# Weight-block sums built in 88 small transfers tied to slabs, and two tiles normed together

## What was changed

The four sums of an FFN are built in 11 parts of 128 rows (256 KB each) in place of 4 parts of 352 rows, so in 88 transfers in place of 32. The order of transfers is given by `sum_step`: a part is copied, the next is copied, and then copies and additions alternate. Transfer i is issued only when transfer i - 2 has landed, and only when VectorE has gone past a given slab: the first FFN's 88 behind slabs 2 to 12 and 14 to 28, the second's behind slabs 46 to 77 (the first mixer), the third's behind slabs 86 to 137, and the fourth's behind slabs 174 to 205 (the second mixer). A down slab that reads sums waits for the parts that it reads, no longer for all. The load of `positions` moves from the first FFN's down stage to its gate stage, and the angles are computed after 44 transfers in place of 32 old ones. At the end of each FFN, the norm of token tile 1 is applied together with that of tile 0, one slab earlier.

```diff
--- before.py
+++ after.py
@@ -65,8 +65,8 @@
 SUMMED = tuple(j for j, d in enumerate(DOWN) if d[0] in (P5, P6, P3, P7))
 T1, T2, T3, T4 = range(4)
 TURNED_BLOCKS = {P5: T1, P6: T2, P7: T3, P4: T4}
-PARTS = 4
-PART = KH * P // PARTS
+PARTS = KH
+SUM_STEPS = 4 * 2 * PARTS
 
 S_FFN = KF + len(DOWN)
 S_MIX = 40
@@ -578,14 +578,15 @@
                     gate_up(n0 + j, gu, layer, j, 0)
                 for c in range(2, KF):
                     gate_and_up(n0 + c, gu, layer, c)
+                    if c == 4 and layer + f == 0:
+                        sp.dma_start(positions_in[:, :], positions[0, :].partition_broadcast(P)).then_inc(pos_in.sem, 16)
                     if c == 12 and layer + f == 0:
                         for t in range(NB):
                             sp.dma_start(xt[:, t, :], token_tile(x_in, t)).then_inc(xt_in[t].sem, 16)
                 for j, (r, k0, kk) in enumerate(DOWN):
                     if r in TURNED_BLOCKS:
-                        if k0 == 0:
-                            for i in range(PARTS):
-                                sp.wait_ge(blocks_summed[i].sem, 16 * (8 * u + 2 * TURNED_BLOCKS[r] + 2))
+                        for k in range(k0, k0 + kk):
+                            sp.wait_ge(blocks_summed[k].sem, 16 * (8 * u + 2 * TURNED_BLOCKS[r] + 2))
                         src = tsum[u][TURNED_BLOCKS[r]].rearrange("(k p) n -> p k n", p=P)[:, k0:k0 + kk, :]
                     else:
                         low_rows, right = {P1: (0, 0), P2: (KH, 0), P3: (KH, HALF)}[r]
@@ -594,8 +595,6 @@
                     if j == 4:
                         sp.wait_ge(hid_f.sem, hid_f.val(layer, 22 * f + 22))
                         rows(layer, 2 * f)
-                        if layer == 0 and f == 0:
-                            sp.dma_start(positions_in[:, :], positions[0, :].partition_broadcast(P)).then_inc(pos_in.sem, 16)
 
             first = tiles(gu1, 0)
             xT_k = xT.rearrange("(k p) t -> p k t", p=P)
@@ -847,7 +846,6 @@
                         act.activation(lut[:, :], ident[:, 0:1], ACT.Sqrt)
                     if j == 20:
                         root(L, 0)
-                    if j == 21:
                         root(L, 1)
                 if L == NORMS - 1:
                     root(L, 2)
@@ -1043,38 +1041,46 @@
                     then(G.tensor_tensor(an, an, part, ALU.add))
                 then(G.tensor_scalar(an, an, 3.1415925, -3.1415925, ALU.min, ALU.max), angles_ready)
 
-            def block_sums(layer, f):
+            def sum_step(i):
+
+                t, m = divmod(i, 2 * PARTS)
+                if m < 2:
+                    return t, m, 0
+                if m % 2 == 0:
+                    return t, m // 2 - 1, 1
+                return (t, (m + 1) // 2, 0) if m < 2 * PARTS - 1 else (t, PARTS - 1, 1)
+
+            def block_sum(layer, f, i, slab):
 
                 u = 2 * layer + f
                 w = (down1, down2)[f][layer]
-                for i in range(PARTS):
-                    rows_ = slice(PART * i, PART * i + PART)
-                    lower = slice(KH * P + PART * i, KH * P + PART * i + PART)
-                    for t in (T1, T2, T3, T4):
-                        begin = {T1: w[rows_, HALF:D], T2: tsum[u][T1, rows_, :], T3: w[rows_, HALF:D], T4: tsum[u][T2, rows_, :]}[t]
-                        add = {T1: w[rows_, 0:HALF], T2: w[lower, HALF:D], T3: w[lower, HALF:D], T4: w[lower, 0:HALF]}[t]
-                        yield i, t, tsum[u][t, rows_, :], begin, add
-
-            def sum_blocks_of(layer, f):
-
-                u = 2 * layer + f
-                steps = list(block_sums(layer, f))
-                for t in (T1, T2, T3, T4):
-                    for i, t_, out_, begin, add in steps:
-                        if t_ == t:
-                            if 8 * u + 2 * t:
-                                pool.wait_ge(blocks_summed[i].sem, 16 * (8 * u + 2 * t))
-                            G.dma_start(out_, begin).then_inc(blocks_summed[i].sem, 16)
-                    for i, t_, out_, begin, add in steps:
-                        if t_ == t:
-                            pool.wait_ge(blocks_summed[i].sem, 16 * (8 * u + 2 * t + 1))
-                            G.dma_start(out_, add, accum_op=ALU.add).then_inc(blocks_summed[i].sem, 16)
-
-            pool.wait_ge(w_lo.sem, 8)
-            sum_blocks_of(0, 0)
+                t, k, adds = sum_step(i)
+                upper, lower = slice(P * k, P * k + P), slice(P * (KH + k), P * (KH + k) + P)
+                pool.wait_ge(w_lo.sem, 2 * slab)
+                if i > 1:
+                    t_, k_, adds_ = sum_step(i - 2)
+                    pool.wait_ge(blocks_summed[k_].sem, 16 * (8 * u + 2 * t_ + adds_ + 1))
+                if 8 * u + 2 * t + adds:
+                    pool.wait_ge(blocks_summed[k].sem, 16 * (8 * u + 2 * t + adds))
+                to = tsum[u][t, upper, :]
+                if adds:
+                    src = {T1: w[upper, 0:HALF], T2: w[lower, HALF:D], T3: w[lower, HALF:D], T4: w[lower, 0:HALF]}[t]
+                    G.dma_start(to, src, accum_op=ALU.add).then_inc(blocks_summed[k].sem, 16)
+                else:
+                    src = {T1: w[upper, HALF:D], T2: tsum[u][T1, upper, :], T3: w[upper, HALF:D], T4: tsum[u][T2, upper, :]}[t]
+                    G.dma_start(to, src).then_inc(blocks_summed[k].sem, 16)
+
+            for i in range(44):
+                block_sum(0, 0, i, 2 + i // 4)
             angles()
-            for layer, f in ((0, 1), (1, 0), (1, 1)):
-                sum_blocks_of(layer, f)
+            for i in range(44, SUM_STEPS):
+                block_sum(0, 0, i, 14 + (i - 44) // 3)
+            for i in range(SUM_STEPS):
+                block_sum(0, 1, i, 46 + i * 32 // SUM_STEPS)
+            for i in range(SUM_STEPS):
+                block_sum(1, 0, i, 86 + i // 4 if i < 80 else 130 + i - 80)
+            for i in range(SUM_STEPS):
+                block_sum(1, 1, i, 174 + i * 32 // SUM_STEPS)
 
 
         @block.vector
@@ -1378,11 +1384,11 @@
                     operand_low(layer, f, j)
                     if j - 2 in ENDS:
                         residual(layer, f, ENDS.index(j - 2))
-                    if j in (20, 21):
-                        if j == 20:
-                            dve.wait_ge(rows_in_.sem, 32 * (L + 1))
-                        scale(L, j - 20)
-                        finish(L, j - 20)
+                    if j == 20:
+                        dve.wait_ge(rows_in_.sem, 32 * (L + 1))
+                        for t in range(2):
+                            scale(L, t)
+                            finish(L, t)
                 if L < NORMS - 1:
                     low(L + 1, 0)
                     low(L + 1, 1)
```

## The program it belongs to

```python
def swiglu(x, w_gu, w_down):
    g, u = jnp.split(x @ w_gu, 2, axis=-1)
    return (jax.nn.silu(g) * u) @ w_down

for l in range(DEPTH):                                   # DEPTH = 2
    x = layer_norm(ALPHA * x + 0.5 * swiglu(x, ffn1_w_gu[l], ffn1_w_down[l]), ln_w[l, 0], ln_b[l, 0])
    mix = hybrid_mixer(x, positions, w_in[l], ...)       # attention, mLSTM, short convolution
    x = layer_norm(ALPHA * x + mix, ln_w[l, 1], ln_b[l, 1])
    x = layer_norm(ALPHA * x + 0.5 * swiglu(x, ffn2_w_gu[l], ffn2_w_down[l]), ln_w[l, 2], ln_b[l, 2])
```

## The kernel as it stood

| | before |
|---|---|
| time, median of 3 runs | 2328.89 us |
| the profiled execution's own time | 2343.26 us |
| its span | 2341.5 us |
| TensorE matmul busy | 2275.1 us, 97% |
| TensorE weight load busy | 2047.8 us, 87% |
| VectorE busy | 1742.4 us, 74% |
| ScalarE busy | 1072.1 us, 46% |
| GpSimd busy | 122.0 us, 5% |
| queue of SyncE's loads | 278.95 MB, 38.4% of 16 DMA engines' span |
| queue of GpSimd's transfers | 92.28 MB, 18.0% of 16 DMA engines' span |

### One profiled run, no edit

How to read it: one execution, slowest core, us unless ns; L and a number is a source line. 1 busy time by engine, 2 the same in 40 slices (tenths; PEclk the granted TensorE clock), 3 DMA queues, 4 the chain that set the end, 5 groups by cost and what they waited for, 6 DMA issues and landing times. The chain is left out here.

```text
span 2341.5 us, 35042 instructions
## 1 busy us (share of the span) xinstructions
PE 2275.1 (97%) x14152; PEld 2047.8 (87%) x14152; DVE 1742.4 (74%) x2414; ACT 1072.1 (46%) x1577; POOL 122.0 (5%) x144
## 2 busy tenths in 40 slices
PE   8897997999999989999999999999999999999998
PEld 8897876888888879999889998888888888999986
DVE  7786886645555469888989888866455555988898
ACT  5443552433443335445554445534344432544554
POOL 0111221111111100000000000000000000000000
PEclk9998998999999999999999999999999999999999
DMA  6999589988889873335633335552232234233364
GB/s 195 234 238 207 177 252 269 238 203 217 225 205 231 224 201 91 109 103 163 197 110 100 109 109 185 180 150 91 86 104 88 84 108 144 74 108 109 109 216 148
DMA packets 343952, 373.98 MB, mean 160 GB/s; under 512 B 16464, under 2 KB 260208, under 8 KB 343280
## 3 DMA queue, kind: packets, MB, share of 16 engines
q1 hardware_dynamic: 312528, 278.95, 38.4%
q0 software_dynamic: 30720, 92.28, 18.0%
q10 hardware_dynamic: 544, 0.52, 0.1%
HBM read 365.39 MB, written 98.58 MB: 198 GB/s over the span
## 5 line engine op out<-in xcount | busy, mean ns | idle before, releaser
L1090 DVE TENSOR_TENSOR wl<-raw,wh 128x1024 fp32r<-128x1024 f32 (+2 forms) x357 | 387.6, 1126 | 259.5 <-ACT wh L693 258.9
L693 ACT ACTIVATE wh<-raw 128x1024 fp32r<-128x1024 f32 (+2 forms) x357 | 332.1, 975 | 186.1 <-PE main L1969 55.7
L1755 PE MATMUL main<-xh,wh 128*128 128x512 f32 x848 | 334.4, 394 | 0.0
L1757 PE MATMUL main<-xl,wh 128*128 128x512 f32 x848 | 330.4, 390 | 0.0
L1756 PE MATMUL main<-xh,wl 128*128 128x512 f32 x848 | 330.2, 389 | 0.0
L1909 PE MATMUL main<-sum_hi,wh 128*128 128x256 f32 x640 | 182.5, 285 | 18.0 <-ACT p5c L818 18.0
L780 ACT ACTIVATE wh<-tw 128x1024 fp32r<-128x1024 f32 x80 | 84.9, 1061 | 250.5 <-PE main L1911 116.9
L1757 PEld LDWEIGHTS main<-xl,wh 128*128 128x128 f32 x848 | 159.2, 188 | 33.8
L1967 PE MATMUL main<-wh,ah 128*128 128x512 f32 x440 | 173.3, 394 | 15.5 <-DVE al L1278 15.1
L1755 PEld LDWEIGHTS main<-xh,wh 128*128 128x128 f32 x848 | 159.2, 188 | 33.1 <-issue 0.3
L1756 PEld LDWEIGHTS main<-xh,wl 128*128 128x128 f32 x848 | 159.3, 188 | 31.9
(11 more groups left out here) (316 smaller groups left out, 5758.8 us busy)
## 6 DMA issues: line engine op xcount, KB each, us to landing
raw<-gu SPq DMA_DIRECT2D x326, 256.0 KB, 4.2
tsum<-down POOLq DMA_DIRECT2D x96, 704.0 KB, 8.1
raw<-w_in SPq DMA_DIRECT2D x100, 512.0 KB, 4.9
raw<-tsum SPq DMA_DIRECT2D x72, 512.0 KB, 4.5
raw<-down SPq DMA_DIRECT2D x60, 512.0 KB, 4.1
tsum<-tsum POOLq DMA_DIRECT2D x32, 704.0 KB, 11.0
raw<-w_branch SPq DMA_DIRECT2D x24, 512.0 KB, 5.3
raw<-tsum SPq DMA_DIRECT2D x32, 256.0 KB, 2.8
```

The costliest lines, as they stand in the source:

```text
L693: ins = act.activation(put(wh[block_of(g)]), get(raw[slot]), ACT.Copy)
L1090: ins = V.tensor_tensor(put(wl[b]), get(raw[slot]), f32(put(wh[b])), ALU.subtract)
L1755: T.matmul(out, hi, rh(k), start=k == 0, stop=False)
L1757: ins = T.matmul(out, hi, rl(k), start=False, stop=k == kk - 1)
```

## Expected

TensorE, 97% busy, was taken to bound nearly every stage. Waits of 39.4 us, clock 9 and norms some 2 made 50 us at most; less 20 left about 30: 2299 us, range 2280 to 2322, faster 0.87.

## Timing with the edit

Change in run time: -1.3%.

The changed kernel takes 2296.65 us (median of 4 runs, 2294.8 to 2300.14) against 2328.17 us (median of 4 runs of the kernel before beside it). The ratio is 0.9865, 95% interval 0.9847 to 0.9883: 31.5 us or 1.4% faster.

The account below looks back on a forecast made before the run.

Parts of the forecast that it names:

- TensorE is busy nearly always, so the change wins what it waits for behind late loads; these waits go: First gate stage 18.0 us, down stages 15.1, first mixer's end 6.3: most of these 39.4 us of TensorE's waits go.
- The clock gives back 9 us, 3 us behind each of three waits: After three long gaps of TensorE the clock ran at 0.50; about 3 us lost at each, 9 us together.
- 50 us at most, less 20: Whole kernel: waits, clock and norms win 50 us at most; 20 us taken off, which leaves about 30.
- An ordinary run has less to win than the profiled one: Whole kernel: the profiled execution is 14 us longer than the median, so an ordinary run probably has less to win.
- The second FFN's gate stage, at 0.9 of the DMA engines, will show small waits: There a quarter of the sums, 105 us in some 200, raises the DMA share from 0.37 to about 0.9.
- The strongest opposite case: First and second FFN: gate loads late by 1.5 us in each of 22 slabs, 66 us, giving 2345 us; slower 0.08.
- Bursts of four 704 KB transfers are what the loads waited behind: At TensorE's three named waits, bursts of four 704 KB sum transfers stood in the same DMA engines as the late loads.
- Spreading the transfers and freeing the first down stage is part of the gain: Sum transfers are spread and most of the first down stage left free of them; no separate size given.
- The common norm saves some 2 us: Norming two tiles together may save some 2 of the 5.0 us that the transposes waited.

## Looking back

### Why the gain came as forecast, and which terms were mis-sized

**The cause.** The kernel before lost its time because loads of weight slabs landed late, and they landed late behind copies from one sum to another, of 704 KB each, issued three within 1.9 us, with a fourth some 7 us later. Four such bursts met stages in which TensorE has no slack and cost it waits of 6.0, 12.0, 12.0 and 6.3 us. Letting only two of these copies be in flight, with nothing else changed, took the time to 0.9906 of before (0.9874 to 0.9939), and no wait of 6 us or more was left but that of the kernel's start. A load of a gate slab took up to 23.1 us to land in the kernel before, 13.1 us with two copies in flight and 8.5 us in the changed kernel. Two windows of the kernel before, at the end of one of the 12 us waits and behind it, show what such a wait costs (TensorE's busy time and matmuls come first after the length; the third column from the end is the granted clock):

```profile
200.00:210.00 10.00, 0.00 (x0) 0.03 (x1) 1.88 (x2) 2.17 (x4) 0.96 (x1) 0.60 0.87 174
210.00:220.00 10.00, 9.99 (x63) 10.00 (x64) 8.73 (x12) 4.27 (x7) 0.94 (x1) 0.72 0.73 107
```

No matmul in the first 10 us, and 63 in the next 10 where 83.5 is the rate at full clock: 2.5 us more are lost after the wait is over, at a clock that spent part of the time at 1.2 GHz. The Trainium skill, "TensorE: Matmul & The Clock Gate", section "What's actually happening", says that the default state is throttled and activity releases the throttle; the trace agrees, as the clock was 0.60 while TensorE stood still and 0.72 in the 10 us after.

**Each step of the prediction:**

- *TensorE is busy nearly always, so the change wins what it waits for behind late loads; these waits go.* Right. Waits of 39.4 us were named (18.0, 15.1 and 6.3) and 33.6 of them went; 5.8 us stayed, and those go with the common norm, since with the norms of the two token tiles one slab apart again 0.3 us stayed.
- *The clock gives back 9 us, 3 us behind each of three waits.* Right in the sum: TensorE is busy 10.2 us less with the same matmuls. But it was four waits and not three. Behind the one of 6.0 us the clock was 0.50 too, with 24 matmuls from 115 to 120 us, and behind the one of 6.3 us it was 0.60 (839.7 to 844.7 us). Shared among the four, 10.2 us are 2.6 us each.
- *50 us at most, less 20.* The profiled span fell by 47.6 us, 37.4 of waits and 10.2 of clock. The 20 us taken off were given two reasons, and one of them made up 16 of them: the profiled execution had that much more to lose than an ordinary run. The other, new waits in the second FFN, came to nothing. That the forecast of 2299 us lies 2 us from the 2296.65 us measured is partly luck.
- *An ordinary run has less to win than the profiled one.* Right: its gain was 31.5 us. The profiled execution of the kernel before was 14 to 15 us over its median, and the changed kernel's (2295.70 us) was 1 us under its own.
- *The second FFN's gate stage, at 0.9 of the DMA engines, will show small waits.* Wrong. The share came to 0.79, and TensorE did not wait once from 814 to 1020 us. The third FFN's transfers took longer than the 200 us put for them: 36 of the 88 fell in the 100 us of the window. The strongest opposite case, 1.5 us lost in every gate slab at a share of 0.9, fell too, and the kernel before already had the stretch that answers it, in the first gate stage:

```profile
120.00:180.00 60.00, 60.00 (x502) 60.00 (x501) 53.09 (x65) 29.30 (x42) 6.90 (x9) 1.00 0.94 242
```

The DMA engines were 0.94 busy for 60 us and TensorE did 502 matmuls without a pause, at the full rate of 8.35 per us. A high share of busy DMA engines did no harm by itself; what harmed was how many copies were queued at one moment.

- *Bursts of four 704 KB transfers are what the loads waited behind.* Too broad. The transfers that read the weights (`down`) are of the same size and were asked for in the same fours, but were issued at most two at once, and no long wait followed them. It was the copies from sum to sum. And not every burst of these costs time: with the old bursts put back into the changed kernel, four copies within 2.1 us at the start of the first down stage were followed by no wait over 1.4 us. What decides how much a burst costs in an FFN is not shown.
- *Spreading the transfers and freeing the first down stage is part of the gain.* Not shown. The changed kernel without any wait behind a slab took 0.9848 of before (0.9819 to 0.9876) and the whole change 0.9865 (0.9847 to 0.9883). Paced with the old bursts of 704 KB it took 0.9943 (0.9922 to 0.9963). The traces leave the pacing some 5.7 us (TensorE waits 25.5 us without it and 19.8 us with it), which the timed ratios neither show nor exclude.
- *The common norm saves some 2 us.* Wrong, in sign as well: the transposes wait as long with it as without (3.6 us, and 3.7 us with the norms apart; the drop from 5.0 us in the kernel before is not its work), and the down products' wait is 5.8 us with it and 0.3 us without. VectorE does tile 1's two operations of 1.28 us ahead of the low parts of the last slab, for which TensorE then waits. The timed ratio with the norms apart, 0.9822 (0.9787 to 0.9857), points the same way, but its interval overlaps the whole change's, so the loss is read from the traces and not shown in the time.

**What made up the gain.** The changed kernel with all sum transfers left out takes 1.85% less than the kernel before. Two copies from sum to sum in flight, and nothing else, win 0.94%. With parts of 256 KB, two in flight for every transfer and no waits behind slabs it is 1.52% (with the early `positions` and the common norm, as in the change). The two intervals just touch, and small parts and two in flight were changed together, so what the size alone wins is not shown. In the traces most of the difference lies in the first down stage: TensorE's waits there are 15.6 us in total with 704 KB parts (copies two in flight) and 9.7 us with 256 KB parts, both unpaced, and 5.3 us in the changed kernel.

**What stays open.** With the rows of the sums 2112 bytes apart the copies' packets were short, and the ratio was 0.991 as well (0.9881 to 0.994); but GpSimd then issued only two of them at once by itself. So many in flight is shown to be needed for the long waits. Whether the long packets are needed too isn't settled, since no run had short packets and three in flight. The Trainium skill, "DMA: Bandwidth & Descriptors", section "Queues, rings and completion order", says that each DMA engine goes round between the queues that have work "at *packet* granularity" and drains a whole packet before it switches. The traces fit that: each 704 KB copy was 16 packets of 44 KB, and with three or four copies queued a load's packets would take turns with that many long ones. None of the runs shows the turns themselves.

### What to carry to other kernels

When one engine's loads come late, look at what other queues were given in the 10 to 20 us before, transfer by transfer: the share of busy DMA engines says little (0.94 for 60 us did no harm here), while three contiguous copies of 704 KB issued within 2 us were followed by waits of up to 12 us. Let background transfers wait for the one two before them. Cutting them small as well went with more of the gain, though its own share was not measured, and where they stand in the kernel did not show in the time. And moving work earlier on an engine that feeds the bottleneck needs a look at what it is moved ahead of.

### What the runs showed of the hardware that was not expected

- GpSimd's transfers were not issued as fast as the program asks. Those of 704 KB that go as short rows went out two at once, and the third after GpSimd had stood idle for some 4 to 8 us without a wait in the program, both the copies with the rows of the sums set apart and those that read `down`. Contiguous ones went out three within 1.9 us. So the layout of a tensor in DRAM changed how many transfers were in flight here.
- A contiguous 704 KB copy from DRAM to DRAM lands in 11.0 us at the median with up to four in flight (9.8 us with the old bursts in the changed kernel) and in 9.0 us with two. With gaps between its rows, two of them at once, it lands in 6.7 us.
- Sum transfers cost the DMA engines 18.0% of a span of 2341.5 us in 704 KB parts and 18.2% of 2293.9 us in 256 KB parts, so nearly three times as many transfers cost them nothing. GpSimd, which issues them, was busy 261.7 us in place of 122.0 us.
